# An encoder block with mLSTM and differential attention: low parts of weights moved to VectorE, a key's turn and the stage of x re-ordered

## The edit

VectorE now makes the low parts of all pieces from the third key of the attention on (`HEADS`, 19 pieces more than before), at places of its program that are fixed by the order of the products (`low_before`). GpSimd keeps the five pieces ahead of them. The turn of key h+1 for odd h+1, and its return, stand in the even head before it, and that key's low part comes behind the softmax's low part. In the stage of x TensorE runs 9 instead of 12 idle products at first and the gate bias' product after the first tile; VectorE squares the first tile behind its low part; ScalarE copies the bias later. At the end the sum of squares comes ahead of the last product.

```diff
+HEADS = SPLIT_PIECES[SPLIT_PIECES.index(("ak", 2, 0)):]
+BY_VECTOR = [piece for piece in SPLIT_PIECES if piece in BY_VECTOR or piece in HEADS]
...
-            keep_busy(12)
-            pe.wait_ge(bias_v, 1)
-            pe.matmul(ps[:, 5, 0:GATES], ones[:], gate_diag[:], start=True, stop=True).then_inc(bias_pe, 1)
+            keep_busy(9)
             pe.wait_ge(wg_v.sem, wg_v.after("lo"))
             for t in range(KT):
...
+                if t == 0:
+                    pe.wait_ge(bias_v, 1)
+                    pe.matmul(ps[:, 5, 0:GATES], ones[:], gate_diag[:], start=True, stop=True).then_inc(bias_pe, 1)
...
+            def low_before(name):
+                while turn_low[0] < len(HEADS):
+                    piece = HEADS[turn_low[0]]
+                    user = before_in_buffer(SPLIT_PIECES.index(piece))
+                    if user is not None and ORDER.index(user) >= ORDER.index(name):
+                        return
+                    dve.wait_ge(w_high, SPLIT_PIECES.index(piece) + 1)
+                    low(parts_of(piece)[:, 1], load_of(piece)[0][:], parts_of(piece)[:, 0]).then_inc(w_low_vector, 1)
+                    turn_low[0] += 1
...
-            dve.wait_ge(x_loaded[0], 16)
-            dve.tensor_tensor(squares[0], xraw[:, 0], xraw[:, 0], ALU.mult).then_inc(squared_v, 1)
             for k in range(KT):
                 x_low(k)
+                if k == 0:
+                    dve.tensor_tensor(squares[0], xraw[:, 0], xraw[:, 0], ALU.mult).then_inc(squared_v, 1)
...
                 softmax(h)
                 if h % 2 == 0:
-                    if h == 0:
-                        ka_turn(1)
-                    ka_low(h + 1)
+                    ka_turn(h + 1)
                     a_values_low(h)
                     if j > 0:
                         output_low(j - 1)
                     pt_low(h)
+                    ka_low(h + 1)
+                    low_before(("av", h))
...
+                    low_before(("wa", j - 1) if j > 0 else ("az", 0))
                     gated(h)
                 elif h < AH - 1:
+                    low_before(("aq", j + 1))
                     ka_copy(h + 1)
                     pt_low(h)
...
                     a_query_low(j + 1)
+                    low_before(("qt", j + 1))
                     a_gate_scaled(j + 1)
-                    ka_turn(h + 2)
                     gated(h)
                     a_gate_product(j + 1)
                 else:
...
-                    low_part(("wa", j))
+                    low_before(("gb", 1))
...
+                if c == 3:
+                    dve.tensor_reduce(tst[:, 4:5], tst[:, 0:4], AX_X, ALU.add).then_inc(tail_v.sem, 1)
                 dve.tensor_tensor(of[:, cols], ring(("wo", c), 0, COLS), post[:, cols], ALU.mult).then_inc(tail_v.sem, 1)
-            dve.tensor_reduce(tst[:, 4:5], tst[:, 0:4], AX_X, ALU.add).then_inc(tail_v.sem, 1)
...
             x_high(0)
-            act.wait_ge(bias_pe, 1)
-            act.activation(gate_sum[PARTS:PARTS + 1], ps[PARTS:PARTS + 1, 5, 0:GATES], ACT.Copy) \
-                .then_inc(bias_a_copied, 1)
...
             act.activation(xo_f[:], xo_raw[:], ACT.Square).then_inc(own_a.sem, 1)
+            act.wait_ge(bias_pe, 1)
+            act.activation(gate_sum[PARTS:PARTS + 1], ps[PARTS:PARTS + 1, 5, 0:GATES], ACT.Copy) \
+                .then_inc(bias_a_copied, 1)
...
                     softmax_exp(h)
-                    if h == 0:
-                        give_back(1)
-                    ka_high(h + 1)
+                    give_back(h + 1)
                     a_values_high(h)
...
                     pt_high(h)
+                    ka_high(h + 1)
...
                     a_gate(j + 1)
-                    give_back(h + 2)
                     head_rstd(h)
```

More of the change, by code:

```diff
@@ L438, in block_kernel @@
         y_v = stage("y_v", "before", "added", "before_last", "added_last", "prod0", "add0", "prod1", "add1")
-        tail_v = stage("tail_v", "c0", "c1", "c2", "c3", "sum", "out0", "out1")
+        tail_v = stage("tail_v", "c0", "c1", "c2", "sum", "c3", "out0", "out1")
         own_a = stage("own_a", "sq", "ln", "rstd", "hi")
@@ L1007, in low_part @@
                         v.then_inc(w_low_vector, 1)
+            turn_low = [0]
+            def low_before(name):
[7 more added lines that the diff above has]
+                    turn_low[0] += 1
             def cells(t):
```

## The program it belongs to

```python
xn = rmsnorm(x, pre_g)                       # x: (1024, 1024) float32
proj = xn @ w_in                             # all branches' inputs
# branch m: convolution, SiLU, bidirectional mLSTM, norm, gates -> h_a
# branch a: 8 heads of differential attention, each with 2 x 64 query/key columns
aq, ak = rope_partial(a_q), rope_partial(a_k)    # 16 of 64 columns of each half head are turned
s = einsum('bhcqd,bhckd->bhcqk', aq, ak) * dh ** -0.5
p = softmax(s)
o = (p[:, :, 0] - lam * p[:, :, 1]) @ av
h_b = rmsnorm(o, a_norm_g) * (1 - lam_init) * silu(a_z)
y = g_a * (h_a @ w_branch_m) + g_b * (h_b @ w_branch_a)
out = x + rmsnorm(y @ w_out, post_g)
```

## Baseline

| what | before |
|---|---|
| time of the profiled execution | 521.01 us |
| span of its slowest core (core 1) | 519.3 us |
| spans of cores 0 to 7 | 512.0, 519.3, 514.5, 509.6, 513.3, 509.7, 512.0, 508.3 us |
| TensorE busy | 496.5 us (96%) |
| VectorE busy | 273.0 us (53%), 479 instructions |
| ScalarE busy | 198.1 us (38%), 328 instructions |
| GpSimd busy | 61.0 us (12%), 31 instructions |
| low part of a piece by GpSimd (L600) | 24, mean 2486 ns, 59.3 us in all |
| an equal subtraction of 128 x 1024 by VectorE (L987, keys) | 8, mean 1222 ns |
| chain that ended last | PE 84%, DMA 5%, DVE 5%, ACT 3% |
| end of the chain: last product of 128 x 256 (L1608), then the sum (L1609) | 0.42 us and 0.07 us |

### One profiled run, no edit

How to read it: one execution, slowest core, us unless ns; L and a number is a source line. 1 busy time by engine, 2 the same in 40 slices (tenths; PEclk the granted TensorE clock), 3 DMA queues, 4 the chain that set the end, 5 groups by cost and what they waited for, 6 DMA issues and landing times.

```text
span 519.3 us, 6857 instructions; the slowest of 8 cores (508.3 to 519.3 us)
## 1 busy us (share of the span) xinstructions
PE 496.5 (96%) x2770; PEld 424.3 (82%) x2770; DVE 273.0 (53%) x479; ACT 198.1 (38%) x328; POOL 61.0 (12%) x31
## 2 busy tenths in 40 slices
PE   6999999999899999999999998899999999999985
PEld 3378888888788888788998877888899888998864
DVE  5787898978744442433434344434264442644632
ACT  4872254435554432213434043241342413424421
POOL 0000020100000000105102050032310323101000
PEclk9999999999999999999999999899999999999999
DMA  8974042729895517288003544010370113706901
GB/s 217 336 240 122 0 132 72 202 67 256 242 267 182 162 42 207 69 235 271 11 1 122 135 126 146 1 40 18 135 255 1 42 24 128 254 1 215 355 39 40
DMA packets 27439, 70.23 MB, mean 135 GB/s; under 512 B 2960, under 2 KB 11920, under 8 KB 27408
## 3 DMA queue, kind: packets, MB, share of 16 engines
q1 hardware_dynamic: 21504, 65.76, 40.5%
q10 hardware_dynamic: 5904, 4.04, 3.2%
HBM read 67.17 MB, written 0.52 MB: 130 GB/s over the span
## 4 chain that ended last, share of the span: by engine, by line
PE 84%; DMA 5%; DVE 5%; ACT 3%; issue 2%; ACTq 1%; SPq 0%; DVEq 0%
PE ps L630 50%; PE ps L638 20%; PE ps L887 2%; PE ps L909 2%; DMA w_raw<-pieces 2%; DMA turn_in<-k_f 2%; DMA k_f<-turn_in 2%; PE ps L680 1%; PE ps L899 1%; PE ps L694 1%; PE ps L661 1%; PE ps L672 1%; PE ps L755 1%; PE ps L774 1%; PE ps L910 1%
## 5 line engine op out<-in xcount | busy, mean ns | idle before, releaser
L630 PE MATMUL ps<-x_split,w_split 128*128 128x512 f32 x576 | 134.7, 392 | 0.0
L630 PEld LDWEIGHTS ps<-x_split,w_split 128*128 128x128 f32 x576 | 107.6, 188 | 23.4 <-issue 1.1
L600 POOL TENSOR_TENSOR w_split<-w_raw,w_split 128x1024 fp32r<-128x1024 f32 x24 | 59.3, 2486 | 383.5 <-ACT w_split L1653 383.5
L630 PE MATMUL ps<-w_split,x_split 128*128 128x256 f32 x768 | 95.5, 286 | 0.9 <-DVE v_split L1455 0.9
L630 PEld LDWEIGHTS ps<-w_split,x_split 128*128 128x128 f32 x768 | 93.9, 194 | 2.6 <-issue 2.6
L638 PE MATMUL ps<-w_raw,x_own_f 128*128 128x256 f32 x352 | 78.8, 380 | 2.0 <-issue 1.9
L638 PEld LDWEIGHTS ps<-w_raw,x_own_f 128*128 128x128 f32 x352 | 66.1, 190 | 12.0 <-issue 3.0
L630 PE MATMUL ps<-pT_m,w_split 128*128 128x512 f32 x192 | 45.5, 396 | 0.0
L630 PEld LDWEIGHTS ps<-pT_m,w_split 128*128 128x128 f32 x192 | 35.9, 188 | 8.5
L1653 ACT ACTIVATE w_split<-w_raw 128x1024 fp32r<-128x1024 f32 x32 | 32.6, 1049 | 24.5 <-DMA w_raw<-pieces 22.5
L1455 DVE SCALAR_TENSOR_TENSOR v_split<-ps,rstd_columns,v_split 128x256 fp32r<-128x256 f32 x32 | 13.8, 477 | 36.1 <-ACT v_split L1653 36.1
(11 more groups left out here) (252 smaller groups left out, 629.5 us busy)
## 6 DMA issues: line engine op xcount, KB each, us to landing
w_raw<-pieces SPq DMA_DIRECT2D x90, 512.0 KB, 7.1
late_raw<-pieces SPq DMA_DIRECT2D x12, 512.0 KB, 13.0
x_tiles<-xT SPq DMA_DIRECT2D x8, 512.0 KB, 10.4
branch_raw<-pieces SPq DMA_DIRECT2D x8, 512.0 KB, 6.7
turn_in<-k_f ACTq DMA_DIRECT2D x16, 64.0 KB, 2.1
k_f<-turn_in ACTq DMA_DIRECT2D x16, 64.0 KB, 4.6
x_own_raw<-xoT SPq DMA_DIRECT2D x1, 528.0 KB, 15.5
order_mask<-consts SPq DMA_DIRECT2D x1, 512.0 KB, 18.0
```

Source lines behind the costliest of these rows:

```text
L600: pool.tensor_tensor(parts_of(piece)[:, 1], load_of(piece)[0][:], parts_of(piece)[:, 0].bitcast(F32), ALU.subtract).then_inc(w_low_pool, 1)
L630: mm = pe.matmul(dst, st(a, k), mv(b, k), start=(start and k == 0 and n == 0), stop=(stop and k == count - 1 and n == len(PASSES) - 1))
```

## Forecast, written ahead of the run

TensorE, busy 96% of the slowest core's span, was taken as the bound. Gains of 3 + 1 + 0.4 less 0.5 made 3.9 us, from the median of 517.5 to 513.6 us, 8 times in 10 between 509.0 and 517.5.

## Timing with the edit

Slower: a run takes 0.79% more time than it did.

| | before | after |
|---|---|---|
| median of the runs | 517.16 us (4 runs) | 521.15 us (4 runs, 520.41 to 521.79) |
| ratio after / before | | 1.0079, 95% interval 1.0050 to 1.0108 |
| profiled execution | 521.01 us | 521.79 us |
| spans of cores 0 to 7 | 512.0, 519.3, 514.5, 509.6, 513.3, 509.7, 512.0, 508.3 us | 517.0, 513.0, 520.0, 514.5, 513.3, 516.2, 518.3, 515.1 us |
| busy, slowest core: VectorE / GpSimd | 273.0 / 61.0 us | 288.7 / 13.9 us |

The kernel is 0.8% slower. The slowest core of the two profiles hides the change, since before it was core 1, where VectorE stood 3.1 us for a late DMA.

The account below looks back on a forecast made before the run.

Parts of the forecast that it names:

- Most of it hides; I count 0.5 us of new waits.: Nineteen low parts moved from GpSimd to VectorE: 23 us more in 220 us where VectorE is about 45% busy, costing 0.5 us.
- strongest way to be slower: VectorE stands before a low part for the weights' high part, delaying softmax low parts; half of 23 us, giving 525 us.
- All of it comes back on this core: Core 1, 300 to 350 us: the 4.9 us lost around the second key's wait return; slowest core falls about 3 us.
- The start is worth 1 us.: Stage of x: without ScalarE's wait and VectorE's 1.22 us square, first gate product starts about 1.2 us earlier; 1 us counted.
- The tail gives 0.4 us.: Kernel end: the sum of squares placed ahead of the last 0.42 us product gains 0.4 us.

## Review

### Why the prediction was wrong

The kernel became 0.8% slower (517.16 to 521.15 us); 513.6 us was forecast, with 509.0 to 517.5 as the range.

**The main cause.** On every core TensorE waits three times, in heads 2, 4 and 6, some 1.27 us for the low parts of the values. Its next products start 15.75 us behind the head's scores in place of 14.2, so each wait costs 1.5 us, together the 4.5 us by which the attention grew from its first to its last score product (226.0 to 230.5 us). It takes two parts of the change at once. The 3.49 us of the weights' low parts on VectorE in the odd head make the next softmax late, and ScalarE, in order, stands in the DMA that returns the turned key until VectorE is through softmax and turn, with the values' high parts behind it. With either part alone the attention stayed at 226 us: with the turn and return put back in the odd head the kernel took 515.79 us (ratio 0.9989 to the kernel before, measured beside it), and with turn and return moved but the low parts left on GpSimd 516.92 us (0.9989). With the return put behind the values' high parts and all else as changed it took 515.37 us, 0.24% less than before (0.9976); and with turn and return moved and 3.46 us of VectorE work that nobody reads in each odd head, no low part moved, it took 521.15 us (1.0064).

**"Most of it hides; I count 0.5 us of new waits."** This is the step that failed. It judged VectorE by its busy share, 45%, where what counted was the slack of one chain: scores, softmax, turn, return, high part, low part, next values. It also gave the return's new place, ahead of the values' high parts, no price. With the turn alone that slack is -0.2 to 1.0 us: the values' low parts start 12.2 to 13.4 us behind the scores, TensorE follows them by 1.0 us (14.73 to 15.75 us in the change), and it is free for them at 14.2 us. Against that kernel the weights' low parts in the odd head delay the softmax, and so all of this, by 1.4 to 2.5 us. The new wait costs 4.5 us, not 0.5. The prediction's strongest way to be slower, that VectorE stands for the weights' high parts, had the direction right and another mechanism: in the attention VectorE waited for such a high part on one core only, 0.4 us, and what cost was the time of the work itself.

**"All of it comes back on this core", about 3 us for the slowest core.** This wait is for the late DMA of the second key of an odd head. Before, core 1 had it (its attention took 232.8 us), and with only start and tail changed two cores had it in part (229.5 and 227.9 us), while in the change, and with the turn alone, no core had it. That fits the wait being gone but does not prove it, since with the turn put back in the odd head no core of the one profile had it either. In any case it is an accident of one or two cores of an execution. The profiled execution took 521.01 us where the median was 517.16, so the median from which the 3 us were taken hardly held them. With the turn alone the ratio was 0.9989 (0.9972 to 1.0006), so the move is worth at most 1.4 us. The error was to take one profiled core's accident as a cost of every run.

**"The start is worth 1 us."** No gain shows: with start and tail alone the ratio was 1.0004 (0.9984 to 1.0023), at most 0.8 us for both. TensorE's first gate product did come earlier, 2.6 to 2.7 us behind the first tile's high part in place of 3.4 to 3.9. But the product of the second tile starts 12.7 us into a core on average after and 12.8 before. ScalarE, freed from the bias product it had waited for (0.7 to 2.8 us on seven cores), then waits for the second tile of x. The line is from the waits of core 2 in the kernel after, the stage of x:

```profile
ACT conv_out L1690 <- DMA x_tiles<-xT: 4.1, 1, 4.1
```

On the eight cores this wait is 0.7 to 4.1 us, and the first score product starts no earlier on average (241.8 against 241.5 us). Behind the wait that was removed stood another one.

**"The tail gives 0.4 us."** About right, 0.3 us: from the end of the last sum of y to the end of core 7 it is 20.1 us in place of 20.4.

### What to carry to other kernels

An engine that is half idle can still be the link of a chain with almost no slack: before moving work to it, take two ends of one head from the timeline and add up what lies between, not the busy share of a window. ScalarE here stood 4.42 us in DMA commands that waited for VectorE, the issuing included, with its own next results behind them; so put such a command behind the results that others need sooner. And two edits that cost nothing apart can cost time together once both draw on the same slack (here 0 and 0 apart, 4.5 us together), so try them both ways.

### What the runs showed of the hardware

A one-input operation of VectorE ended only once the GpSimd operation beside it had ended. In the kernel before, core 7, the scaling of the gate (128 x 256) took 1.51 us and ended at 367.94 us, 0.16 us behind GpSimd's third low part (360.66 + 7.12 = 367.78). On cores 0 and 3 it ended 0.15 us behind it as well (372.13 against 371.98, 369.20 against 369.05). First that row of GpSimd, then the one of VectorE:

```profile
360.66 7.12 POOL L600 TENSOR_TENSOR w_split<-w_raw,w_split 128x1024 fp32r<-128x1024 f32 x3 [16.95 <-ACT w_split L1653]
...
366.43 1.51 DVE L1438 TENSOR_SCALAR a_gate_work<-a_gate_z 128x256 f32<-128x256 f32 x1
```

In the kernel after, with GpSimd idle there, the four of them on core 7 take 286 to 295 ns:

```profile
L1454 DVE TENSOR_SCALAR a_gate_work<-a_gate_z x4: 286/286/295, 270.7 to 440.0; 128x256 f32<-128x256 f32 x4
```

The Trainium skill, "SBUF — State Buffer", section "Who interferes with whom", says that VectorE in a two-port mode, or with two inputs in SBUF against a GpSimd operation that reads SBUF, and GpSimd take one port pair in turn, the second to come being blocked until the first is done. The trace agrees: 1.51 us against 0.29, ended behind the other's end. The following multiply with two SBUF inputs took up to 2.50 us beside GpSimd and 0.43 without. So part of VectorE's new work was paid back by operations that no longer wait: with only the turn moved, scaling and multiply ahead of head 2 took 1.15 + 2.50 us on core 0, where they take 0.29 + 0.43 without GpSimd beside them. This would explain why 3.49 us of low parts put the softmax only 1.4 to 2.5 us later; no run isolates it.

How much of the 0.24% that the kernel with the return behind the high parts gains comes from which part (the tail, the turn, the free port) was not isolated.
